# Where two gaps lie in SBUF: 192 bytes instead of 64 behind the high weights, and a new gap ahead of the attention's output rows

## What was changed

`STAGGER` becomes 48 words (192 bytes). That widens the gap behind `w_high`, the one ahead of `hcl`, and the filler ahead of `more` in the experts' stage, which is computed from it. A third gap of the same size, `_stagger_dsa`, is put ahead of `y_dsa_low`, `y_dsa`, `aq`, `ak` and `y_dsa_high`. No instruction is added, removed or moved; only addresses differ.

```diff
-STAGGER = 16
+STAGGER = 48
...
                 stat = sb(m, "stat", 128, 2, 4)
+                _stagger_dsa = sb(m, "stagger_dsa", 128, STAGGER)
                 with ExitStack() as same:
                     y_dsa_low = sbr(same, "y_dsa_low", 128, H, SEQ)
```

## The computation

```python
n = _rmsnorm(h, pre_mix_norm)            # h: 16 meta tokens + 256 tokens, 1024 wide
proj = n @ w_in                          # gdn q,k,v,z; dsa q,k,v; index q,k; two gates
merged = (sigmoid(gate_a) * (y_gdn @ w_branch_gdn)
          + sigmoid(gate_b) * (y_dsa @ w_branch_dsa))
h = h + _rmsnorm(merged @ w_out, post_mix_norm)
u = square(relu(_rmsnorm(h, pre_mlp_norm) @ w_up))       # 256 x 4096
h = h + _rmsnorm(u @ w_down, post_mlp_norm)
# second block: modulate, q2/k2/v2/f2 projections of tokens and context,
# differential attention, FFT branch, merge, w_out_2,
# then 16 experts (hidden 512, two per token), gated sum, final rmsnorm
```

## Baseline

| moving operand | against `w_high` | against `ring_low` |
|---|---|---|
| `nMs`, `up`, `heads`, `four`, `merged2`, `y_gdn` (high and low) | 64 | 160 |
| `hcl` | 192 | 32 |
| `merged_high`, `merged_low` | 64, 192 | 160 |
| `y_dsa_high`, `y_dsa_low` | 128, 0 | 224 |
| `nT_high`, `nT_low` | all of 0, 64, 128, 192 in turn | all four of 32, 96, 160, 224 |

### Profiler output for the unedited kernel

The page is one execution under the profiler, slowest core; times in us unless marked ns, Lnnn a source line. Parts: engine busy times, 40 slices in busy tenths (PEclk is TensorE's granted clock), DMA queues, the critical chain, the costliest instruction groups (busy, mean ns, idle before and its releaser), DMA issues.

```text
span 1215.7 us, 21656 instructions
## 1 busy us (share of the span) xinstructions
PE 1167.3 (96%) x9064; PEld 1003.6 (83%) x9064; DVE 661.8 (54%) x1145; ACT 497.2 (41%) x795; POOL 85.2 (7%) x92
## 2 busy tenths in 40 slices
PE   7999899999999989999989999999999899999996
PEld 6998789998979969999979889767899766666665
DVE  5777875588776476655455342775557522121223
ACT  4766523635383555553524322567343211111112
POOL 2451320000000100000100000000002000000000
PEclk8999999999999999999989999999999899999999
DMA  9544240444404746554564322303857899999970
GB/s 365 198 146 174 70 174 2 144 168 139 174 36 176 257 186 250 203 181 172 179 237 174 111 98 73 137 2 131 318 188 303 332 422 420 420 421 421 421 322 35
DMA packets 36205, 254.61 MB, mean 209 GB/s; under 512 B 4048, under 2 KB 4192, under 8 KB 5904
## 3 DMA queue, kind: packets, MB, share of 16 engines
q1 hardware_dynamic: 33552, 237.84, 50.9%
q0 software_dynamic: 2560, 15.42, 3.3%
HBM read 252.19 MB, written 1.05 MB: 208 GB/s over the span
## 4 chain that ended last, share of the span: by engine, by line
PE 87%; DVE 9%; ACT 2%; issue 2%; DMA 1%; DVEq 0%; SPq 0%; ACTq 0%
PE bank L1342 14%; PE bank L684 12%; PE bank L678 12%; PE bank L679 12%; PE bank L640 8%; PE bank L1063 5%; PE bank L1150 4%; PE bank L1070 2%; PE bank L731 2%; PE bank L1361 1%; PE bank L700 1%; PE bank L860 1%; DVE ring_low L2037 1%; PE bank L1252 1%; PE bank L1176 1%
## 5 line engine op out<-in xcount | busy, mean ns | idle before, releaser
L2037 DVE TENSOR_TENSOR ring_low<-ring,w_high 128x2048 fp32r<-128x2048 f32 x104 | 238.0, 2290 | 165.3 <-ACT w_high L1568 165.2
L1568 ACT ACTIVATE w_high<-ring 128x2048 fp32r<-128x2048 f32 x104 | 199.0, 1914 | 282.5 <-PE bank L684 192.5
L678 PE MATMUL bank<-nT_high,w_high 128*128 128x256 f32 (+1 forms) x448 | 114.6, 295 | 0.0
L678 PEld LDWEIGHTS bank<-nT_high,w_high 128*128 128x128 f32 x448 | 84.3, 188 | 2.6 <-issue 2.4
L1342 PE MATMUL bank<-more,xs 128*64 128x256 f32 x768 | 84.5, 379 | 0.0
L1342 PEld LDWEIGHTS bank<-more,xs 128*64 128x64 f32 x768 | 55.1, 137 | 29.8 <-issue 2.9
L678 PE MATMUL bank<-hcl,w_high 128*128 128x256 f32 (+1 forms) x272 | 73.0, 306 | 0.0
L679 PE MATMUL bank<-hcl,w_high 128*128 128x256 f32 (+1 forms) x272 | 71.1, 298 | 0.0
L679 PE MATMUL bank<-nT_low,w_high 128*128 128x256 f32 (+1 forms) x272 | 64.8, 280 | 0.0
L1063 PE MATMUL bank<-up,w_high 128*128 128x256 f32 x512 | 62.5, 279 | 0.0
L678 PE MATMUL bank<-nMs,w_high 128*128 128x256 f32 x256 | 60.1, 280 | 2.0 <-DVE nMs L2429 2.0
(11 more groups left out here) (557 smaller groups left out, 2462.3 us busy)
## 6 DMA issues: line engine op xcount, KB each, us to landing
ring<-stream SPq DMA_DIRECT2D x163, 1024.0 KB, 5.0
more<-stream SPq DMA_DIRECT2D x60, 1024.0 KB, 16.6
more<-stream POOLq DMA_DIRECT2D x10, 1024.0 KB, 15.0
c<-constants_one SPq DMA_DIRECT2D x1, 1657.0 KB, 15.9
qc<-h_in SPq DMA_DIRECT2D x4, 272.0 KB, 3.7
c<-constants_two POOLq DMA_DIRECT2D x1, 1056.0 KB, 9.7
beside<-stream POOLq DMA_DIRECT2D x1, 1024.0 KB, 12.0
hT<-h_in POOLq DMA_DIRECT2D x1, 1024.0 KB, 5.9
```

The source lines that it names most:

```text
L678: nc.tensor.matmul(into[j], w, high_x(k), start=first, stop=False, skip_group_check=True)
L1568: A(w_high[:, d % 2, :], ring[:, s, :], ACT.Copy).then_inc(high_ready, 1)
L2037: TT(ring_low[:, s, :], ring[:, s, :], w_high[:, d % 2, :], sub).then_inc(low_ready, 1)
```

## Timing with the edit

Change in run time: -0.27%.

The kernel after takes 1214.45 us (median of 22 runs, 1208.99 to 1218.42), the one before 1216.71 us (22 runs, 1212.95 to 1220.85). The ratio is 0.9973, with a 95% interval of 0.9963 to 0.9983: 3.3 us less (2.1 to 4.5), inside what was called no change. It goes with the means of the runs (1213.3 against 1216.5 us); the two medians are only 2.3 us apart. The forecast was 1214.6 us, from a gain of 3.9 us. The profiled execution has a span of 1208.8 us, 6.9 us under that of before.

A forecast was written before the change was run, and what follows sets the result against it. PE bounds the kernel, busy 96% of the span. Terms -4.1 - 0.2 + 0.5 - 0.1 = -3.9 us take the median from 1218.45 to 1214.6 us (chance 0.50); range 1209.5 to 1222.0 us.

The forecast's parts named there:

- what was called no change: Whole kernel: a median between 1212.4 and 1224.5 us, within about 0.5% (6.1 us); chance 0.70.
- PE's pace is what changes, by the distance of moving and stationary operand: Dense matmuls: weight load and moving-operand read meet in a phase depending on their distance, giving 113.4 or 117.8 ns each.
- 24 slow units at 0.17 us: Units on `up`, `merged2`, `heads`, `four`, `y_gdn` going from 64/160 to 192/32: each 5.67 to 5.50 us, 4.1 us less.
- the term for entries: About eight first units behind an interruption in moved stages, four of nine starting slow at 192: 0.5 us off the gain.
- 20 quick units at 0.01: 16 units on `nMs` and 4 on `up`, already quick: 5.51 to 5.50 us each, 0.2 us less.
- 192 falls back to quick: Dense units: at distance 192 a slow unit is followed by a quick one; 64 keeps its pace or goes slow.
- `y_dsa` 0.1 us less: Four `y_dsa` units, distances (128, 0) becoming (192, 64): between 0.5 us less and 0.2 more, taken as 0.1 less.
- `merged` and `nT` at 0: `merged` exchanges 64 and 192, `nT` has all four distances before and after: no change; bound for `nT` 2.5 us either way.
- the lead over the weights' transfers: Experts' stage: some 16 us between the last weight transfers and last matmuls, so PE's 4 us gain reaches the end.
- Nothing changes: Rival: 64 and 192 are alike, with a period of 128 bytes, only `y_dsa` moves; 1218.4 us, chance 0.26.
- Drawn anew at each interruption: Rival: 192 holds its pace as 64 does, redrawn at interruptions, so the long `nMs` and `up` runs decide; 1217 us, chance 0.14.
- Slower: Rival: the long `nMs` run falls into the slow pace and holds it; given 1222 us, chance 0.10.

The follow-up runs named there:

- before_again: The kernel before with no edit, run again for a second profile: 1218.88 us, one run.
- no_dsa_gap: The kernel before with `STAGGER` at 48 words but without the third gap ahead of `y_dsa_low`: 1214.06 us, ratio 0.9977 to the kernel before.
- gap0: The kernel before with `STAGGER` 0, both gaps left out, `nMs` and `up` at distance 0, `hcl` at 64: 1221.4 us, ratio 1.0046.
- all192_nt: Against the kernel before, further gaps put `y_gdn`, `y_dsa`, `merged` and all behind at 192 and 32, `nT` placed as in the kernel after: 1209.73 us, ratio 0.9951.
- gap128: The kernel before with 128 bytes behind `w_high` (`STAGGER` 32) and 16 words ahead of `hcl`, which comes to 0: 1222.17 us, one run.
- gap448: The kernel before with 448 bytes behind `w_high` (`STAGGER` 112), 48 words ahead of `hcl`, no gap ahead of `y_dsa_low`: 1214.31 us, one run.
- dsa_gap_only: The kernel before with only a 64-byte gap ahead of `y_dsa_low`, `STAGGER` staying 16: 1217.79 us, ratio 1.0008.
- after_again: The kernel after with no edit, run again for a second profile: 1212.64 us, ratio 0.997 to the kernel before.

## Looking back

### Why the prediction held

**PE's pace is what changes, by the distance of moving and stationary operand: held.** Five distances in the MLP (0, 64, 128, 192, 448) gave paces that follow it, and 448 goes with 192. The rule of the Trainium skill weighed ahead ("SBUF — State Buffer", "Who interferes with whom"), by which PE's two read ports are independent and PE never waits on anyone, would have all five alike; the runs don't agree, with 113.5 ns at 192 and 119.3 at 0.

**24 slow units at 0.17 us: held in size, less in number.** `up` 5 to 16 gave 66.53 - 64.50 = 2.03 us for 12 x 0.17 = 2.04. `merged2` gave 0.5 of 0.7 us. `heads` and `four` kept a slow unit each behind an interruption, as the term for entries said. `y_gdn` is quick in all four in the first profile and three of four in the second.

**20 quick units at 0.01: held in this pair of profiles** (0.24 us), but it was a draw. Against before_again the same stages give 94.09 - 91.50 = 2.6 and 25.93 - 25.24 = 0.7 us. By pace alone the change is worth 3.1 us against the first profile of before and some 6 against the second, and the fitted 4.8 over many runs lies between. The step that failed here is the unsaid one: that the profiled execution of before stands for its median. The median of the three runs at hand lay within 1 us of it and hid that.

**192 falls back to quick: held from unit to unit, not within a unit.** Over all profiles, a slow unit at 192 and 32 with another right behind it was followed by a quick one 17 times of 17 (113.4 to 115.0 ns; once in `nMs`, in no_dsa_gap, otherwise on `hcl` and `merged`); at 64 and 160 the next one was slow 83 times of 83. But the unit that starts slow at 192 stays slow to its last matmul on `w_high` (117.8 ns), as do `y_gdn` and `y_dsa` between `nT` units and three `v2` units of gap0. Every gap moves the distances to `w_high` and to `ring_low` by the same amount, so which of the two, 192 or 32, turns the pace back is not shown. The pair in `nMs` of no_dsa_gap, a slow unit (3.88 us to its low part, 0.22 of it the first matmul's start) and the quick one behind it (3.65 us):

```profile
447.67 0.39 PE L679 MATMUL bank<-nMs,w_high 128*128 128x256 f32 x1
...
451.55 2.04 PE L685 MATMUL bank<-nMs,ring_low 128*128 128x256 f32 x16
453.42 0.28 PE L679 MATMUL bank<-nMs,w_high 128*128 128x256 f32 x1
...
457.07 2.02 PE L685 MATMUL bank<-nMs,ring_low 128*128 128x256 f32 x16
```

**`y_dsa` 0.1 us less: wrong, it is 0.1 us more.** Its two pairs of distances run at 118.0 and 117.5 ns after, and ran at 113.9 and 116.4 with both parts at 192 and `nT` at its new place (all192_nt).

**`merged` and `nT` at 0: held** (117.3 to 117.0 ns on `w_high`; the convolution +0.1 us, the token units +0.9 ns on `ring_low`); so did `v2` at 117.8 ns, `hcl`, and the lead over the weights' transfers.

**What was missing** is the clock: by the fitted line 1.7 us back, of 4.8 won. A forecast of 3.9 from one draw and a result of 3.3 agree partly because two omissions, the slower average of before and the clock after, nearly cancel. That the median itself came within 0.2 us of the 1214.6 forecast is luck: the base, 1218.45 us from three runs, was 1.7 us above the median of the 22 (1216.71), and the forecast gain was 1.6 us above the 2.3 between the medians.

**The rivals.** "Nothing changes" needed a period of 128 bytes. 0 and 128 differ (gap0 and gap128), and 64 and 192 do in what a slow unit is followed by; gap448 doesn't bear on it, since 448 and 64 are the same place modulo 128 too. As a time, though, no change can't be told from the result by the bound of 0.5%. "Drawn anew at each interruption" fits 64; at 192 the entry may be slow, but isn't held. "Slower" needed `nMs` to take and hold the slow pace: its first unit did start slow (117.8 ns), other matmuls stand between it and the second, and the second was quick. In no_dsa_gap the second was slow as well (118.0 ns), and the third, right behind it, quick.

### What to carry to other kernels

Where matmuls of a dense product start farther apart than in another stretch of the same shape at the same clock, look at the addresses: here the start of the moving operand less that of the weights, modulo 256 bytes, was worth 4 to 5% of a matmul's time (113.5 against 117.7 to 119.3 ns), and a gap of a few words buys it. Look at what runs ahead too: the same distances gave different paces on `y_dsa` when another tensor had moved. A state that is drawn per execution makes one profile a sample: count slow units in two or three before building a sum on them. And read the granted clock of each timed run beside its time: here it differed between kernels by what the fitted line prices at a third of the gain.

### What the runs showed of the hardware

- Pace of a 256-column matmul on `w_high` by distance, in the MLP: 0, 119.3 ns; 64, 113.4 or 117.7, held over up to 32 units; 128, 118.6; 192 and 448, 113.5 but for units behind other work, which can start at 117.8 and keep it to their last matmul on `w_high`. On `ring_low`, whose distance is 96 more: 96, 120.1; 160, 117.4 or 118.9; 224, 118.2; 32, 116.4.
- Equal distances don't always give equal paces: `y_dsa` at 192, 64 and 32 took 118.0 ns on `w_high` in the kernel after and 116.6 in dsa_gap_only. Moving `nT` alone (with its high, low and rest parts) turned the eight units on `y_gdn` and `y_dsa` from mostly slow (13 of 16) to all quick (8 of 8).
- The kernels after, after_again and no_dsa_gap, with the wider first gap, got a mean clock of 0.9875 to 0.9878 in their timed runs, against 0.9899 in the kernel before. Its cause was not found.
